# Down projection of a decoder block in 2x2 block products with seven multiplications, in float16, with the sums of half the tokens held in SBUF

### What is the reference?

```python
h2 = rmsnorm(x, ffn_norm_w)
up = causal_dwconv(h2 @ w_ffn_up, conv_w, conv_b)        # 2048 -> 2 * 5632
a, b = split(up, 2)
x = x + (silu(a) * b) @ w_ffn_down                       # [2048 x 5632] @ [5632 x 2048]
return rmsnorm(x, final_norm_w)
```

### What does the change do?

The down projection becomes a set of 2x2 block products. One unit takes two token tiles, two column groups of 512 and two groups of H contraction chunks, and needs seven products of H matmuls in place of eight. The 44 chunks are split as 16, 14 and 14 (H is 8, 7 and 7). The order is: two halves of the tokens, in each three contraction parts, in each two pairs of column groups (12 visits), in each four units. A visit's four weight blocks (b11, b12, b22, b21) are loaded from float32 DRAM with a cast to float16, so every weight is loaded twice in the run; b12 and b22 have two buffers each, b11 and b21 one. VectorE makes three further blocks (t1, t2, t4), overwrites b12 with a fourth (t3), makes four sums of the activations per unit and contraction part, and adds products to the token tiles seven times per unit. The eight token tiles of a half stay in SBUF for its six visits (scr_x3 is gone). The gated activations are float16 in DRAM, laid out by chunk. The up projection's last unit runs its taps and its gate inside the down projection's first two units.

```diff
+KPS = [(0, 8), (16, 7), (30, 7)]
+D_VISITS = [(th, kp, cp) for th in range(2) for kp in range(3) for cp in range(2)]
+NDV = len(D_VISITS)
+D_UNITS = [(w, u) for w in range(NDV) for u in range(4)]
+ND = len(D_UNITS)
+D_BLOCKS = ("b11", "b12", "b22", "b21")
...
+    block = [128, HC, 512]
+    x_tiles(r, 4, 5, r + 8192)
+    x_tiles(r + 8192, 0, 2, a)
+    lay(nc, k, a, [(f"d_{n}", block, F16) for n in ("b11", "b21", "b120", "b220")], p1)
+    x_tiles(lay(nc, k, p1, [(f"d_{n}", block, F16) for n in ("b121", "b221")], b), 2, 4, b)
+    lay(nc, k, b, [(f"d_{n}", block, F16) for n in ("t1", "t2", "t4")], s1)
+    gate_pair(x_tiles(s1, 5, 6, s2), 2, s2)
+    gate_pair(s2, 1, temps)
+    y = gate_pair(x_tiles(temps, 6, 8, top), 3, top)
+    lay(nc, k, y, [("e_wbc", [128, D], F32), ("e_junk", [128, 1024], BF16)] + [(f"e_{n}", [128, NT], F32) for n in ("s0", "s1", "ss", "sd", "rstd")], top)
+    gate_pair(top, 0)
...
+DOWN_PRODUCTS = {"p1": ("y", "a11", "b11"), "p2": ("x", "a12", "b21"), "p3": ("z", "s4", "b22"),
+                 "p4": ("y", "a22", "t4"), "p5": ("z", "s1", "t1"), "p6": ("y", "s2", "t2"), "p7": ("y", "s3", "b12")}
...
+def pe_d_product(pe, k, m, what):
+    T = k.tile
+    w, u = D_UNITS[m]
+    th, kp, cp = D_VISITS[w]
+    H = KPS[kp][1]
+    kind, acts, weights = DOWN_PRODUCTS[what]
+    block = T["d_" + d_block(weights, w)]
+    bank = k.ps[d_bank(kind, m)]
+    for kc in range(H):
+        if acts in ("s1", "s2", "s4"):
+            tokens = T[f"d_{acts}{u}"][:, kc, :]
+        elif acts in ("a11", "a12"):
+            tokens = T[f"d_a{u}"][:, (acts == "a12") * H + kc, 0:128]
+            tokens = T[f"d_a{u}"][:, (acts == "a22") * H + kc, 128:256]
+        mm = pe.matmul(bank[:, :], tokens, block[:, kc, :], start=(kc == 0 and what in OPENS), stop=(kc == H - 1),
+                       skip_group_check=True)
+    mm.then_inc(*k.psum_full.mark("d_" + what, m))
+def pe_d_first(pe, k, m):
+    w, u = D_UNITS[m]
+    pe.wait_ge(*k.gtt_in[u].at(*D_VISITS[w][:2]))
+    pe.wait_ge(*k.dw_in["b11"].at(w))
+    pe.wait_ge(*(k.dve_out.at("d_c21", m - 2) if m >= 2 else k.act_out.at("f_c21", NU - 2 + m)))
+    pe_d_product(pe, k, m, "p1")
+def pe_d_second(pe, k, m):
+    w, u = D_UNITS[m]
+    pe.wait_ge(*k.dw_in["b21"].at(w))
+    pe.wait_ge(*(k.dve_out.at("d_c11", m - 2) if m >= 2 else k.dve_out.at("f_c11", NU - 2 + m)))
+    pe_d_product(pe, k, m, "p2")
+def pe_d_unit(pe, k, m):
+    w, u = D_UNITS[m]
+    th, kp, cp = D_VISITS[w]
+    pe.wait_ge(*k.dve_out.at("d_s1", m))
+    pe.wait_ge(*k.dve_out.at("d_t2", w))
+    pe.wait_ge(*k.dve_out.at("d_sum2", th, kp, u))
+    pe_d_product(pe, k, m, "p6")
+    pe.wait_ge(*(k.dve_out.at("d_c12", m - 2) if m >= 2 else k.dve_out.at("f_c12", NU - 2 + m)))
+    pe_d_product(pe, k, m, "p5")
+    if m + 1 < ND:
+        pe_d_first(pe, k, m + 1)
+    pe.wait_ge(*k.dve_out.at("d_u2", m))
+    pe.wait_ge(*k.dve_out.at("d_t3", w))
+    pe.wait_ge(*k.dve_out.at("d_sum3", th, kp, u))
+    pe_d_product(pe, k, m, "p7")
+    if m + 1 < ND:
+        pe_d_second(pe, k, m + 1)
+    pe.wait_ge(*k.dve_out.at("d_c22", m))
+    pe.wait_ge(*k.dve_out.at("d_sum4", th, kp, u))
+    pe.wait_ge(*k.dw_in[d_block("b22", w)].at(w))
+    pe_d_product(pe, k, m, "p3")
+    pe.wait_ge(*k.dve_out.at("d_u3", m))
+    pe.wait_ge(*k.dve_out.at("d_t4", w))
+    pe_d_product(pe, k, m, "p4")
...
+def act_d_squares(act, k, m):
+
+    T = k.tile
+    w, u = D_UNITS[m]
+    th, kp, cp = D_VISITS[w]
+    for row in range(2):
+        i, t = 2 * u + row, 8 * th + 2 * u + row
+        act.wait_ge(*k.dve_out.at("d_c12" if row == 0 else "d_c21", m))
+        if row == 1 or u > 0:
+            act.wait_ge(*k.act_out.at("e_sq", cp, t - 1))
+        elif (th, cp) != (0, 0):
+            act.wait_ge(*k.act_out.at("e_sq", 1 - cp, 8 * th + (7 if cp else -1)))
+        act.activation(out=T["e_junk"][:], in_=T[f"e_x{i}"][:, 1024 * cp:1024 * cp + 1024], func=AF.Square,
+                       accum_out=T[f"e_s{cp}"][:, t:t + 1]).then_inc(*k.act_out.mark("e_sq", cp, t))
...
+def dve_d_weights(dve, k, w, which, part):
+    T = k.tile
+    H = KPS[D_VISITS[w][1]][1]
+    sl = slice(0, 4) if part == 0 else slice(4, H)
+    b12, b22 = d_block("b12", w), d_block("b22", w)
+    if part == 0 and w == 0 and which == 1:
+        dve.wait_ge(*k.psum_full.at("p3", UNIT_AT[NFF - 1, 0]))
+    elif part == 0 and w > 0 and which != 3:
+        dve.wait_ge(*k.psum_full.at({1: "d_p5", 2: "d_p6", 4: "d_p4"}[which], d_last_of(w - 1)))
+    if part == 0 and which == 1:
+        dve.wait_ge(*k.dw_in["b11"].at(w))
+        dve.wait_ge(*k.dw_in[b12].at(w))
+    elif part == 0 and which == 2:
+        dve.wait_ge(*k.dw_in[b22].at(w))
+    elif part == 0 and which == 4:
+        dve.wait_ge(*k.dw_in["b21"].at(w))
+    if which in (2, 3):
+        dve.wait_ge(*k.dve_out.at("d_t1", w, part))
+    elif which == 4:
+        dve.wait_ge(*k.dve_out.at("d_t2", w, part))
+    out, x, y = {1: ("t1", b12, "b11"), 2: ("t2", b22, "t1"), 3: (b12, b22, b12), 4: ("t4", "b21", "t2")}[which]
+    dve.tensor_tensor(out=T["d_" + out][:, sl, :], in0=T["d_" + x][:, sl, :], in1=T["d_" + y][:, sl, :],
+                      op=ALU.subtract).then_inc(*k.dve_out.mark(f"d_t{which}", w, part))
+    k.dve_out.also(f"d_t{which}", w)
+def dve_d_sum(dve, k, s, u, which):
+    T = k.tile
+    th, kp = divmod(s, 3)
+    H = KPS[kp][1]
+    a = T[f"d_a{u}"]
+    a11, a12, a21, a22 = (a[:, 0:H, 0:128], a[:, H:2 * H, 0:128], a[:, 0:H, 128:256], a[:, H:2 * H, 128:256])
+    s1, s2, s4 = (T[f"d_s{n}{u}"][:, 0:H, :] for n in (1, 2, 4))
+    if which == 1:
+        dve.wait_ge(*k.gtt_in[u].at(th, kp))
+    else:
+        dve.wait_ge(*k.dve_out.at("d_sum2" if which == 4 else "d_sum1", th, kp, u))
+    out, x, y, op = {1: (s1, a21, a22, ALU.add), 2: (s2, s1, a11, ALU.subtract), 3: (a21, a11, a21, ALU.subtract),
+                     4: (s4, a12, s2, ALU.subtract)}[which]
+    dve.tensor_tensor(out=out, in0=x, in1=y, op=op).then_inc(*k.dve_out.mark(f"d_sum{which}", th, kp, u))
+def dve_d_add(dve, k, m, what):
+    w, u = D_UNITS[m]
+    th, kp, cp = D_VISITS[w]
+    product, kind, row, col, before = {
+        "s1": ("p1", "y", 0, 0, None), "c11": ("p2", "x", 0, 0, "s1"), "u2": ("p6", "y", 0, 1, None),
+        "c12": ("p3", "z", 0, 1, "u2"), "c22": ("p5", "z", 1, 1, None), "u3": ("p7", "y", 1, 1, "c22"),
+        "c21": ("p4", "y", 1, 0, None)}[what]
+    x = k.tile[f"e_x{2 * u + row}"][:, 1024 * cp + 512 * col:1024 * cp + 512 * col + 512]
+    dve.wait_ge(*k.psum_full.at("d_" + product, m))
+    if kp == 0 and cp == 0:
+        dve.wait_ge(*k.xr_in[2 * u + row].at(th))
+    if before is not None:
+        dve.wait_ge(*k.dve_out.at("d_" + before, m))
+    dve.tensor_tensor(out=x, in0=k.ps[d_bank(kind, m)][:, :], in1=x, op=ALU.add).then_inc(
+        *k.dve_out.mark("d_" + what, m))
+def dve_d_final(dve, k, m, row):
+    w, u = D_UNITS[m]
+    t = 8 * D_VISITS[w][0] + 2 * u + row
+    if t == 0:
+        dve.wait_ge(*k.const_in.at("final"))
+    xr = k.tile[f"e_x{2 * u + row}"]
+    dve_rstd(dve, k, "e", t, xr, k.tile["e_wbc"], xr).then_inc(*k.dve_out.mark("e_y", t))
+def dve_d_between(dve, k, m, place):
+    w, u = D_UNITS[m]
+    th, kp, cp = D_VISITS[w]
+    s = 3 * th + kp
+    if u == 3 and w + 1 < NDV and 1 <= place <= 4:
+        dve_d_weights(dve, k, w + 1, *((1, 0), (1, 1), (2, 0), (2, 1))[place - 1])
+    if u == 0 and place in (0, 1, 3, 4):
+        dve_d_weights(dve, k, w, *{0: (3, 0), 1: (3, 1), 3: (4, 0), 4: (4, 1)}[place])
+    if m == 0 and place in (2, 3):
+        dve_f_tap(dve, k, NU - 1, "a", 3 - place)
+    elif m == 1 and place in (0, 1):
+        dve_f_tap(dve, k, NU - 1, "b", 1 - place)
+    elif m == 1 and place == 2:
+        dve_f_gate(dve, k, NU - 1)
+        k.dve_out.also("end", "ffn_up")
+    turn = {(0, 1): (s, 2), (0, 2): (s, 3), (1, 1): (s + 1, 0), (1, 2): (s + 1, 1)}.get((cp, u))
+    if m == 0:
+        turn = (0, 1)
+    if turn is not None and turn[0] < 6 and place >= 3:
+        dve_d_sum(dve, k, *turn, place - 2)
+    if m >= 1 and place in (3, 5):
+        w0, u0 = D_UNITS[m - 1]
+        if D_VISITS[w0][1:] == (2, 1):
+            dve_d_final(dve, k, m - 1, (place - 3) // 2)
 def dve_ffn_down(dve, k):
-
-    T = k.tile
-    for n, (half, t, q) in enumerate(DOWN):
-        m = half * NT + t
-        xr = T[f"e_xr{m % 4}"]
-        cs = slice(q * 512, (q + 1) * 512)
-        dve.wait_ge(*k.psum_full.at("d_mm", n))
-        dve.wait_ge(*k.xr_in[m % 4].at(m))
-        dve.tensor_tensor(out=xr[:, cs], in0=k.ps[DOWN_BANKS[n % 8]][:, :], in1=xr[:, cs], op=ALU.add).then_inc(
-            *k.dve_out.mark("d_sum", half, t, q))
-        if half == 1 and n == DOWN_LAST[1, t]:
-            if t == 0:
-                dve.wait_ge(*k.const_in.at("final"))
-            dve_rstd(dve, k, "e", t, xr, T["e_wbc"], xr).then_inc(*k.dve_out.mark("e_y", t))
+    dve_d_add(dve, k, 0, "s1")
+    dve_d_add(dve, k, 0, "c11")
+    for m in range(ND):
```

(130 more changed lines are left out.)

136 lines of the change are left out of this document (36 added, 100 removed).

### What did one profiled run look like?

One profiled execution on the slowest core, in us unless ns is written; L12 is line 12 of the kernel. 1 busy time (PEld: TensorE's weight loads), 2 busy tenths in 40 slices (PEclk: granted clock), 3 DMA queues, 4 the chain that ended last, 5 costly groups with the idle time before them and its releaser, 6 DMA issues.

```text
span 3811.1 us, 54089 instructions; the slowest of 8 cores (3770.8 to 3811.1 us)
## 1 busy us (share of the span) xinstructions
PE 3590.5 (94%) x17984; PEld 1684.7 (44%) x17984; DVE 1786.6 (47%) x3545; ACT 1164.6 (31%) x2025; POOL 164.0 (4%) x310
## 2 busy tenths in 40 slices
PE   6989887999987999999599999999999998999998
PEld 3445443444433444444244444444444443444444
DVE  3356665454452112112133877777777773111222
ACT  5345554123332111111032444444444441000111
POOL 0100000000000000000000000000000010110000
PEclk9999998999988999999899999999999998999999
DMA  8468776232264233222764333333433378768442
GB/s 236 85 106 136 121 131 109 48 62 41 41 92 96 57 61 76 48 46 42 163 222 139 63 67 67 65 67 66 87 64 64 66 126 184 224 178 196 158 150 86
DMA packets 416905, 393.67 MB, mean 103 GB/s; under 512 B 345472, under 2 KB 359936, under 8 KB 401792
## 3 DMA queue, kind: packets, MB, share of 16 engines
q1 hardware_dynamic: 373088, 250.74, 25.6%
q0 software_dynamic: 43552, 139.48, 21.7%
HBM read 385.44 MB, written 93.85 MB: 126 GB/s over the span
## 4 chain that ended last, share of the span: by engine, by line
PE 86%; DMA 7%; DVE 3%; issue 2%; SPq 1%; ACT 1%; DVEq 0%; ACTq 0%; POOLq 0%
PE ps L361 27%; PE ps L762 27%; PE ps L885 15%; PE ps L369 7%; PE ps L713 6%; DMA m_pt<-m_p 2%; DVE m_s L1318 1%; DMA o_mgt<-scr_mg 1%; PE ps L525 1%; PE ps L492 1%; DMA fring<-w_upt 1%; DMA scr_gt<-f_g 1%; DMA p_xt<-x 1%; SPq L1931 1%; DMA scr_mfill<-m_k 1%
## 5 line engine op out<-in xcount | busy, mean ns | idle before, releaser
L361 PE MATMUL ps<-hT,wt 128*128 128x512 bf16 x3712 | 848.4, 383 | 4.9 <-DVE r_rt L1215 2.6
L885 PE MATMUL ps<-d_wd,d_gtt 128*128 128x512 bf16 x2816 | 609.4, 380 | 6.6 <-DVE e_xr L1652 6.6
L361 PEld LDWEIGHTS ps<-hT,wt 128*128 128x128 bf16 x3712 | 362.3, 99 | 426.1 <-issue 20.8
L885 PEld LDWEIGHTS ps<-d_wd,d_gtt 128*128 128x128 bf16 x2816 | 275.8, 98 | 340.0 <-issue 8.7
L369 PE MATMUL ps<-wv,hT 128*128 128x512 bf16 x1536 | 358.1, 385 | 0.0
L762 PE MATMUL ps<-h,fring 128*128 128x512 f16 x1376 | 328.4, 382 | 13.1 <-DMA fring<-w_upt 11.7
L762 PE MATMUL ps<-h,f_t 128*128 128x512 f16 x1376 | 327.5, 381 | 1.0 <-ACT f_u L1104 1.0
L1473 DVE TENSOR_TENSOR g_sg<-ps,g_sg 128x512 f32<-128x512 f32 x128 | 82.5, 686 | 508.4 <-PE ps L361 507.1
L762 PE MATMUL ps<-h_s,f_t 128*128 128x512 f16 x1376 | 311.0, 379 | 0.4 <-DVE h L1513 0.4
L1652 DVE TENSOR_TENSOR e_xr<-ps,e_xr 128x512 f32<-128x512 f32 x128 | 87.9, 691 | 442.7 <-PE ps L885 400.7
L713 PE MATMUL ps<-o_wout,o_mgt 128*128 128x512 bf16 x1024 | 229.0, 385 | 36.0 <-DMA o_mgt<-scr_mg 36.0
(11 more groups left out here) (148 smaller groups left out, 3556.8 us busy)
## 6 DMA issues: line engine op xcount, KB each, us to landing
fring<-w_upt POOLq DMA_DIRECT2D x98, 512.0 KB, 7.2
wt<-w_cols POOLq DMA_DIRECT2D x71, 512.0 KB, 7.5
e_xr<-scr_x SPq DMA_DIRECT2D x32, 1024.0 KB, 7.2
scr_gt<-f_g SPq DMA_DIRECT2D x88, 256.0 KB, 2.6
d_gtt<-scr_gt SPq DMA_DIRECT2D x32, 704.0 KB, 8.4
p_xt<-x SPq DMA_DIRECT2D x16, 1024.0 KB, 11.3
o_xb<-x SPq DMA_DIRECT2D x16, 1024.0 KB, 6.6
scr_x<-o_xb SPq DMA_DIRECT2D x16, 1024.0 KB, 4.7
```

Of the source, the lines that this page charges most:

```text
L361: mm = pe.matmul(k.ps[bank][:, :], wt[:, w0 + kc, :], acts[:, kc, j * 512:(j + 1) * 512], start=(kc == 0), stop=(kc == last))
L885: mm = pe.matmul(k.ps[DOWN_BANKS[n % 8]][:, :], gt[:, kc * 128:(kc + 1) * 128], T[f"d_wd{w}"][:, kc, :], start=(kc == 0), stop=(kc == NH - 1))
```

### What were the times without the change?

| | |
|---|---|
| time before, median of 3 | 3827.01 us (3818.05 to 3937.61) |
| profiled execution, span of its slowest core (core 5) | 3811.1 us |
| spans of the other cores | 3770.8 to 3801.4 us |
| mean granted TensorE clock, by core | 0.977 to 0.983 of full speed |
| PE busy over the span | 3590.5 us (94%) |
| DVE busy over the span | 1786.6 us (47%) |
| last matmul of the up projection | ends near 3185 us |
| last matmul of the down projection | ends near 3801 us |

### What was expected?

The prediction took the kernel, where the change acts, to be bound by TensorE's matmuls. Its terms, -76 saved, +10 for t3 and t4, +28 for blocks, +8 for activations, gave -30 us: 3797 us, range 3750 to 3870.

### Did it help?

About level: a run takes 0.44% more time than it did.

The changed kernel takes 3837.69 us (median of 11 runs, the lowest 3820.83) against 3827.01 us (median of 11, the lowest 3809.45). The ratio to the kernel before is 1.0044, 95% interval [1.0022, 1.0065]: about 17 us slower. The profiled execution spans 3837.7 us on its slowest core (core 4); the median over the eight cores' spans is 3816.5 us, before it was 3797.0 us. In some executions the cores of one die were granted a lower clock; the two medians of 11 take these in, and the ratios leave them out.

The account below looks back on a forecast made before the run.

Parts of the forecast that it names:

- The 76 us of matmuls saved: Down projection, TensorE: 2464 matmuls in place of 2816, 533 us in place of 609.4, all saved on the path setting the end.
- late single-buffered blocks: Changes of visit in the down projection: TensorE waits 2 to 3 us at each of 11, 28 us.
- a slack of 9.1 to 10.4 us: Block b11, one buffer: time from being free to being wanted, six products later; its load expected at 10 to 12 us.
- t3 and t4: First unit of each visit: these VectorE-made weight blocks come about 0.4 us late each, 10 us in all.
- VectorE's own rates: Down projection: 0.69 us per PSUM add, 2.29 us per 4096-column weight difference; about 430 us of work in 533.
- Waits for fresh activations: Down projection: TensorE waits another 8 us where VectorE waits for fresh activations.
- the hand-over and the tail I leave even: Hand-over from the up projection and end of the kernel: no change in time.
- The strongest rival: Casting loads on saturated DMA engines: blocks 12 us late at 11 changes of visit, 132 us, about 3901 us; no chance given.
- The DMA engines' work in the stage: Down projection: transfers want 475 us of 533, so they seldom run alone.

### Why was the prediction wrong?

Forecast was 30 us faster (3797 us); measured is 0.44% slower, about 17 us, at 3837.69 us. The range of 3750 to 3870 us holds it, but the direction is wrong.

**Main cause.** The 76 us of matmuls saved were spent again, and more, on TensorE's waits (95 us in the stage) and on matmuls at half clock behind them (14 us). 63 us of these lie at two places, one of which the prediction put at nothing and one of which it did not name. The turn from the first to the second half of the tokens costs 39 us (32 of waits, 7 at half clock), the hand-over from the up projection 24 us (19 and 4). With the stores and reloads of the turn left out, the kernel fell from 1.0044 to 0.9983 of the time before, and the turn from 39 to 18 us. With the second unit's activations loaded one unit earlier, the wait of 13 to 17 us before that unit was gone on all eight cores, the hand-over fell from 24 to 13 us, and the time from 1.0044 to 1.0013 (intervals that overlap).

**The saving was right.** 2464 matmuls in place of 2816, at 0.2158 us each, are 76 us less. TensorE's busy time in the stage fell only by some 50 us, in part because some of them ran at half clock. (The page's fall, from 3590.5 to 3522.8 us, goes with 551 records fewer, of which only 352 are matmuls saved; the second profile lacks some of earlier stages.)

**The ordinary changes of visit came out near their price.** The prediction priced late single-buffered blocks at 28 us for eleven changes; at ten of them they cost 26.4 us of waits and 1.5 us at half clock. That the median fits so closely is partly luck: it is 16 to 35 us by core, and 15 to 27 us in the medians of the other kernels that load these blocks in the same way. At the eleventh change, the turn, the price did not hold at all (below). A block of 896 KB landed in 10.3 us, against a slack of 9.1 to 10.4 us. An example, core 4: the first row waits for b11, the second for b21, the third and fourth for t3 and t4.

```profile
3392.15 3.18 PE L891 MATMUL ps<-d_b,d_a 128*128 128x512 f16 x14 [2.70 <-DMA d_b<-w_dnt]
3397.76 3.14 PE L891 MATMUL ps<-d_b,d_a 128*128 128x512 f16 x7 [2.42 <-DMA d_b<-w_dnt]
...
3409.22 3.18 PE L891 MATMUL ps<-d_b,d_a 128*128 128x512 f16 x14 [0.63 <-DVE d_b L1744]
...
3414.50 1.67 PE L891 MATMUL ps<-d_t,d_a 128*128 128x512 f16 x7 [0.59 <-DVE d_t L1744]
```

**t3 and t4 were a little undersized**: 15.1 us at ten visits (1.5 each), not 10 at twelve. VectorE's own rates held: 690 ns for a PSUM add, 1216 ns for 2048 columns of a difference (2.43 us for 4096, where 2.29 us was used), which points to the order of its work and not to its speed; no run parts them. **Waits for fresh activations**, put at 8 us, are hidden outside the turn and the hand-over: all that is left in the stage is 3 us.

**The step that failed first: "the hand-over and the tail I leave even".** Before the change, the first activation tiles of the down projection had been loaded long before the up projection ended. In the changed kernel the second unit's tile shares memory with what the last unit of the up projection reads. Its load can only go out when that unit ends (3171 us on core 4), is wanted two products later, and took 22 us among loads of x and of weights; TensorE stood 16.75 us for it on that core. This could be read from the diff: the address of the tile, the wait in front of its load, and the 9.1 us that a smaller such load took before the change were all there. The end of the up projection did become 8 us cheaper (17.9 to 9.7 us lost in its last 100 us), where 4 weight loads of 1 MB for the next stage are issued in place of 12 of up to 512 KB; no run tests whether this is why. The tail was not even either: from the last matmul to the end it takes 15.6 us, before 10.4, as the last unit ends two tiles and VectorE scales both after it (2.35 us each).

**The step that was missing: the turn of the token halves.** Eight token tiles stay in SBUF for six visits, and no ninth exists. So at the turn every tile has to be finished, normed, stored and reloaded before the second half may add to it. All this falls into some 90 us, together with four activation loads and a visit's weights. Core 4, changed kernel, TensorE:

```profile
3481.56 4.69 PE L891 MATMUL ps<-d_b,d_a 128*128 128x512 f16 x21 [3.98 <-DVE e_x L1780]
...
3502.94 5.32 PE L891 MATMUL ps<-d_b,d_a 128*128 128x512 f16 x15 [10.65 <-DVE d_s L1763]
3511.92 3.57 PE L891 MATMUL ps<-d_b,d_a 128*128 128x512 f16 x8 [3.66 <-DMA d_b<-w_dnt]
...
3536.59 3.57 PE L891 MATMUL ps<-d_t,d_a 128*128 128x512 f16 x8 [5.68 <-DVE d_t L1744]
...
3556.55 3.57 PE L891 MATMUL ps<-d_t,d_a 128*128 128x512 f16 x8 [5.55 <-DVE e_x L1780]
```

and SyncE's issues:

```profile
3481.37 0.38 SPq L2197 DMA_DIRECT2D d_a<-scr_gt  x1
3481.84 6.93 SPq L2205 DMA_DIRECT2D e_x<-scr_x  x2
3496.88 5.27 SPq L2210 DMA_DIRECT2D out<-e_x  x2
3502.24 0.60 SPq L2197 DMA_DIRECT2D d_a<-scr_gt  x1
3517.70 3.43 SPq L2205 DMA_DIRECT2D e_x<-scr_x  x2
3521.22 1.09 SPq L2210 DMA_DIRECT2D out<-e_x  x2
3522.41 0.43 SPq L2197 DMA_DIRECT2D d_a<-scr_gt  x1
```

The rows named after VectorE are only in part VectorE's slowness. Before the product that starts at 3502.94 us TensorE waits for block b11 and for an add that empties a PSUM bank, and not for the sums (L1763) that the row names. The issue of b11's load, with its time to landing, and VectorE's rows:

```profile
3483.77 0.53 POOL L1895 DMA_DIRECT2D d_b<-w_dnt  x1 [30.65 <-PE ps L891]
DMA to landing us min/median/max: 18.9/18.9/18.9
...
3493.59 0.69 DVE L1763 TENSOR_TENSOR d_s<-d_a 128x1024 f16<-128x1024 f16 x1 [7.98 <-DMA d_a<-scr_gt]
...
3501.66 0.68 DVE L1780 TENSOR_TENSOR e_x<-ps,e_x 128x512 f32<-128x512 f32 x1
...
3529.76 1.29 DVE L1780 TENSOR_TENSOR e_x<-ps,e_x 128x512 f32<-128x512 f32 x2 [4.45 <-DMA e_x<-scr_x]
...
3555.01 1.29 DVE L1780 TENSOR_TENSOR e_x<-ps,e_x 128x512 f32<-128x512 f32 x2 [10.05 <-DMA e_x<-scr_x]
```

The add ends at 3502.34 us: it stood in VectorE's order behind a wait of 8 us for an activation load and then behind two scalings of 2.35 us each. The load of b11 lands at 3502.70 us, 18.9 us after its issue, where blocks of its size (1024 KB) took 14.0 us in the median of the stage, and that of b21 took 24.9 us. So both ways to this product are late by nearly the same (within 3 us on seven of the eight cores; on core 4 and one other the block comes last), and taking one of them away leaves the other. With the scaling left out this wait was some 9 us (median of the cores) as before, with the block last on five of eight; with the stores and reloads left out it was 2.3 us. The later waits for adds, 5.68 and 5.55 us, stand behind waits of 4.5 and 10 us for reloaded tiles.

The reloads wait in SyncE's queue for the stores, and the next activation load stands behind them (nothing goes out between 3502.8 and 3517.7 us). The four combinations of leaving out scaling, or stores and reloads, part the causes. Of the turn's 39 us, 33 stay without the scaling of the norms, 18 without the stores and reloads, 7 without both. So at the turn the stores and reloads are worth 21 to 26 us and the scaling, eight operations of 2.35 us among the adds, 6 to 11 us; in time the scaling alone gave no gain that was measured (1.0053 against 1.0044). The weight loads share in the crowd: with b11 and b21 loaded only once, the turn was 24 us. Whether the stores and reloads cost by their bytes (the DMA engines were 0.89 busy) or by their place in SyncE's order was not parted.

**The strongest rival was the wrong one.** The prediction's way to a slower kernel was late casting loads at every change of visit, 12 us each. At the ten ordinary changes they cost 2.8 us each. Only at the turn was the crowd of that rival real: there b11 and b21 took 18.9 and 24.9 us to land. With these blocks loaded once the kernel got to 0.9963, from 1.0044, so they matter, but the stage still lost 22 us at the hand-over and 24 at the turn. The DMA engines' work in the stage had been put at 475 us and was (0.359 + 0.264) x 678 = 422 us: enough room on average, and none in the two stretches where it was wanted.

**The whole sum** in medians over the cores: -76 (matmuls) - 8 (end of the up projection) - 5 (waits of the down projection before) + 24 (hand-over) + 39 (turn) + 28 (blocks) + 15 (t3, t4) + 3 + 5 (tail) = +25 us, where the cores' median span grew by 19.5 us and the timed ratio gives 17 us; the 6 to 8 us between them are not placed. With the hand-over's load early, the turn's stores and reloads out and b11 and b21 loaded once, the ratio was 0.9890 and the stage 585.4 us, of which 532 are matmuls. So most of the saving is there to be had where the waits are taken away, though two of the three edits leave out needed work and show only what the waits are worth.

### What carries over to other kernels?

A saving on the engine that sets the pace is worth its count of instructions only where the data keeps coming. Add a term for every place where buffers all change hands at once: the first tiles of a stage (whose memory are they on, and how long ahead of use can their load go out?) and each point where a set of resident tiles is stored and refilled. Such a place has to be priced at the landing times of a crowded moment (here 12 to 29 us at the turn), not at those of an average one (6 to 10 us). And read a wait that names an in-order engine one step further back (here VectorE itself had stood waiting for a transfer), and against the landing times of every load that the same instruction waits for (here a weight block landed 0.4 us behind VectorE's add).

### What did the runs show of the hardware?

**Part of a long wait is paid a second time, in clock.** In the turn's stretch the granted clock was 0.84 of full speed, at the hand-over 0.76, and 0.98 and 0.99 elsewhere. It alternates between its two levels: a matmul's record has a median of 379 ns and a longest of 634 ns. After the wait of 16.75 us the first matmuls run at the lower level (24 in 8.28 us, where 24 took 5.34 us elsewhere). After the wait of 3.98 us at the turn they do not (21 in 4.69 us). Over the stage, half clock costs some 17 us per core, before it was 0 to 1.6 us on the cores with whole records. The Trainium skill, "TensorE: Matmul & The Clock Gate", section "HAM oscillation — how this bites in real kernels", describes a matmul stream that waits for DMA, drops to half rate and starts its next stretch cold; this trace agrees behind the wait of 16.75 us, and in part behind the one of 10.65 us (15 matmuls in 5.32 us).

**Issuing a transfer can hold the issuing queue.** Two loads of x took SyncE 15.23 us to issue at the hand-over, and two others 5.8 us at the turn (6.93 us less a wait of 1.1 us for a store between them), where one issue took 0.3 to 0.6 us in the quiet; the load behind them (3186.78 us) was late by that much.

**A casting load beside other traffic took far longer than an estimate for one alone.** Blocks of 1024 KB written took 14.0 us in the median of the stage, those of 896 KB 10.3 us. The Trainium skill, "DMA: Bandwidth & Descriptors", section "Anatomy of one DMA — SWDGE (gpsimd) path", fits one such transfer at 2.0 us plus its bytes at 436 GB/s; an estimate by that page is 4.4 us for 1 MB written, or 6.8 us if the 2 MB read are what counts. The measured landings are two to three times that beside other traffic, and the measurement decides; no run here has such a load alone.
